# Retention head, tail, accumulator banks and attention steps reordered in a four-layer decoder trunk

### Which function is being tuned?

```python
D_MODEL = 1024; SEQ = 2048; DEPTH = 4; MEM_LEN = 256; RET_HEADS = XA_HEADS = 4; D_FF = 4096
for i in range(DEPTH):                      # mixers: retention, gMLP, short conv, retention
    kind, j = i % 3, i // 3
    hn = rms_norm(h, norm_mix_g[i])
    if kind == 0:
        mix = retention_mixer(hn, positions, ret_w_in[j], ret_gn_g[j], ret_w_out[j])
    elif kind == 1:
        mix = gmlp_mixer(hn, ...)
    else:
        mix = short_conv_mixer(hn, ...)
    h = h + mix
    h = h + memory_cross_attention(rms_norm(h, norm_xa_g[i]), rms_norm(mem, norm_mem_g[i]), ...)
    h = h + sq_relu_mlp(rms_norm(h, norm_ffn_g[i]), ffn_w1[i], ffn_w2[i])
return rms_norm(h, norm_f_g)

def retention_mixer(xn, positions, w_in, gn_g, w_out):
    q, k, v, g = split(xn @ w_in)           # q, k rotated by the angles of the positions
    # per chunk of 128: s = q k^T * decay; o = s v + (q R) * xi; R = R * decay + (k * zeta)^T v
    # o: group norm per head
    return (silu(g) * o) @ w_out
def memory_cross_attention(xn, mem_n, w_q, w_kv, w_o):
    # s = (xn w_q) k^T / 16, p = softmax(s), o = p v, returns o @ w_o
...
```

### What was edited?

Five groups of edits, with no arithmetic added or taken out. (1) The first two blocks of x, the parameters, positions, mask and the identity matrix are loaded in another order; the identity has its own signal; the norm of block 1 is finished inside unit 0 and those of blocks 2 and 3 one unit later than before, with the squares in halves. (2) In layer 0, the norm of the memory is taken in halves in units 4 to 11, out of a buffer that is free then; memory is stored scaled and loaded again before attention. (3) In units 14 and 15 the gate projections of unit 15, the key and value projections of attention (mk, mv) and the norms are interleaved in another order. (4) Transposes (ktr, gotr) take banks of the pool "proj" in place of "mix"; norms, mk, mv and G take other pools. (5) In attention PV starts one step later, VW is spread over six steps and the sums for the MLP norm come one step later; in the gMLP one product (gu) changes places.

```diff
@@ class Banks
-             "s": (0, 2), "t": (4,), "pv": (5, 6, 7)}
+             "s": (0, 2), "t": (4,), "pv": (5, 6, 7), "first": (0, 1, 6, 7)}
@@ xa_bufs
-        B = dict(memT=P.sb(tag + "memT", R0, (KC, MEM), F32), kT=P.sb(tag + "kT", R1, (KC, MEM), BF16),
+        B = dict(memT=P.sb(tag + "memT", R0, (KC, MEM), F32), kT=P.sb(tag + "kT", R1 + 4096, (KC, MEM), BF16),
...
+        B["mh"] = P.sb(tag + "mh", R4, (4, MEM), F32)
+        B["msq"] = P.sb(tag + "msq", R4 + 4096, (KC, MEM), BF16)
@@ class Pe
-    def ms(self, tag, tb):
+    def ms(self, tag, tb, pool):
-        pool = "proj" if tag[0] == "mix" or (tag[1] % 3 == 0 and tb < 3) else "pv"
@@ ktr
-        pb = P.ps.take(pe, "mix", g["kz"], l, u, 3).bitcast(BF16)
+        pb = P.ps.take(pe, "proj", g["kz"], l, u, 3).bitcast(BF16)
+        if l == 0 and u == 0:
+            g["id_in"].wait_ge(pe)
@@ gotr
-        pb = P.ps.take(pe, "mix", g[("goT0", "goT1")[r]], l, u, r, 1).bitcast(BF16)
+        pb = P.ps.take(pe, "proj", g[("goT0", "goT1")[r]], l, u, r, 1).bitcast(BF16)
@@ mk, mv, G
-        pb = P.ps.take(pe, "proj", g["k_out"], l, m)[:, 0:MEM]
+        pb = P.ps.take(pe, "all" if l % 3 else "proj", g["k_out"], l, m)[:, 0:MEM]
@@ class Dve
+    def mi_half(self, l, i):
+        P, dve, g, B = self.P, self.e, self.g, self.P.xa[l]
+        if i:
+            g["m_inv"].wait_ge(dve, l)
+        else:
+            g["mem_in"].wait_ge(dve, "half", 2)
+        for c in range(4):
+            ins = dve.tensor_tensor(out=B["mh"][:, c, :], in0=B["mh"][:, c, :], in1=B["minv"], op=ALU.mult)
+        g["mi"].then_inc(ins, i)
@@ drive_rt, the head
     if l == 0:
         E.trig(l, 1)
-        norm_a(E, mix, 1)
     else:
-        norm_b(E, mix, 3)
+        norm_b(E, mix, 3, "proj")
     for c4 in range(4):
         E.vproj(l, 0, c4, "rg")
     if l == 0:
-        norm_b(E, mix, 1)
+        norm_a(E, mix, 1)
+        E.angles(l, 2)
+        E.trig(l, 2)
...
         E.sco(l, u, 1)
+        if l == 0 and u < 3:
+            norm_b(E, mix, u + 1, "r0")
@@ drive_rt, in each unit
-        if u < 14:
-            E.vproj(l, n, 0, "rg")
+        if u == 14:
+            norm_a(E, xa, 0)
+        E.vproj(l, n, 0, "rg")
...
-        if u < 14:
-            E.vproj(l, n, 3, "rg")
-    norm_b(E, xa, 0)
+        E.vproj(l, n, 3 if u < 14 else 1, "rg")
     E.ktr(l, 15)
+    E.vproj(l, 15, 2, "rg")
     E.on(l, 14)
-    E.vproj(l, 15, 0, "rg")
     E.sco(l, 15, 0)
-    E.vproj(l, 15, 1, "rg")
+    norm_b(E, xa, 0, "proj")
+    E.vproj(l, 15, 3, "rg")
     E.sco(l, 15, 1)
+    E.mk(l, 0)
+    E.mk(l, 1)
     E.go(l, 14)
     E.state(l, 15, 0)
     E.out(l, 15, 0)
     E.sco(l, 15, 2)
-    E.vproj(l, 15, 2, "rg")
-    E.gotr(l, 14, 0)
-    E.stat(l, 15, 0)
+    E.mk(l, 2)
+    E.mk(l, 3)
     E.state(l, 15, 1)
     E.out(l, 15, 1)
+    E.gotr(l, 14, 0)
...
+    E.mk(l, 6)
+    E.mk(l, 7)
+    E.on(l, 15)
     for m in range(4):
-        E.mk(l, m)
-    E.on(l, 15)
+        E.mv(l, m)
+    E.go(l, 15)
     for m in range(4, KC):
-        E.mk(l, m)
-    norm_a(E, xa, 2)
-    E.go(l, 15)
-    for m in range(KC):
         E.mv(l, m)
-    norm_b(E, xa, 2)
     E.gotr(l, 15, 0)
@@ drive_xa
-    for n in range(21):
+    done = (0, 3, 6, 9, 12, 14, 16)
+    for n in range(22):
...
-        if n >= 5:
-            tb, q = divmod(n - 5, 4)
+        if n >= 6:
+            tb, q = divmod(n - 6, 4)
             E.PV(l, tb, q * 2)
             E.PV(l, tb, q * 2 + 1)
...
+        if late and n == 6:
+            norm_b(E, xa, 2, "pv")
+            norm_a(E, xa, 3)
+        if n == (8 if late else 6):
+            norm_b(E, xa, 3, "pv")
@@ prog_sp
-    load_x(0)
+    load_x(0, 0)
     g["par_in"].then_inc(...)
     g["one_in"].then_inc(...)
-    g["one_in"].then_inc(sp.dma_start(out=P.IDENT, in_=T["ident_bf"][:, :]), by=16)
...
+    load_x(0, 1)
+    load_pos(0)
+    landed(P, sp, ("rv", 0, 0))
+    load_pos(1)
+    load_x(1, 0)
+    load_x(1, 1)
+    load_mask(0)
+    load_pos(2)
+    g["id_in"].then_inc(sp.dma_start(out=P.IDENT, in_=T["ident_bf"][:, :]), by=16)
```

More of the change, by code:

```diff
@@ L440, in none @@
         return
[L442 to L444 removed]
+    sq = raw = xn = inv = angles = memnorm = gn = trig = mem_inv = mem_sq = stat = go = nrm = gln = conv_y = kzc = on = gm_wm = sq_last = sq_half = mi_half = none
+    def ms(self, tag, tb, pool):
         P, pe, g = self.P, self.e, self.g
[L446 removed]
         pb = P.ps.take(pe, pool, g["ms"], tag, tb)
@@ L452, in ms, with ss @@
         g["ss"].then_inc(ins, tag, tb)
-    def ss(self, tag, tb):
+    def ss(self, tag, tb, pool):
         P, pe, g = self.P, self.e, self.g
-        pb = P.ps.take(pe, "pv", g["ln"], tag, tb)
+        pb = P.ps.take(pe, pool, g["ln"], tag, tb)
         g["sq"].wait_ge(pe, tag, tb)
@@ L463, in ss_last @@
         P, pe, g = self.P, self.e, self.g
-        pb = P.ps.take(pe, "pv", g["ln"], tag, 3)
+        pb = P.ps.take(pe, "all", g["ln"], tag, 3)
         for c in range(KC):
@@ L488, in vproj @@
         wv = slot_view(P, (which, l, h), KC, 512)
-        pb = P.ps.take(pe, "proj", g[which + "_o"], l, u, c4)
+        pb = P.ps.take(pe, "first" if u == 0 and which == "rv" else "proj", g[which + "_o"], l, u, c4)
         g["raw"].wait_ge(pe, ("mix", l), tb)
@@ L582, in mv @@
         wv = slot_view(P, ("xv", l, m // 4), KC, 512)
-        pb = P.ps.take(pe, "proj", g["v_out"], l, m)[:, 0:MEM]
+        pb = P.ps.take(pe, "all" if l % 3 else "proj", g["v_out"], l, m)[:, 0:MEM]
         for k in range(KC):
@@ L592, in G @@
         wq = slot_view(P, ("xq", l, hp), 4, D)
-        pb = P.ps.take(pe, "proj", g["Go_out"] if m % 2 else g["G_out"], l, hp, m)
+        pb = P.ps.take(pe, "all" if l % 3 else "proj", g["Go_out"] if m % 2 else g["G_out"], l, hp, m)
         for hh in range(2):
@@ L742 @@
     ms = raw = xn = ss = angles = memnorm = proj = mem_ss = rwo = stat = go = nrm = sco = state = mv = PV = w2 = none
-    gs = gwo = cwo = conv_y = gln = kzc = gn = VW = gm_wm = ss_last = none
+    gs = gwo = cwo = conv_y = gln = kzc = gn = VW = gm_wm = ss_last = mi_half = none
     def sq(self, tag, tb):
@@ L751, in sq, with sq_half @@
         P.sqlast = (tag, tb)
-        if tag == ("mix", 0) and tb == 0:
-            g["sq"].then_inc(act.activation(out=P.SQ[:, 0:4, :], in_=P.HT[:, 0:4, tsl(tb)], func=AF.Square), "first")
-            g["x_inb"].wait_ge(act)
+        if tag == ("mix", 0) and tb < 2:
+            g["sq"].then_inc(act.activation(out=P.SQ[:, 0:4, :], in_=P.HT[:, 0:4, tsl(tb)], func=AF.Square), "first", tb)
+            g["x_inb%d" % tb].wait_ge(act)
             g["sq"].then_inc(act.activation(out=P.SQ[:, 4:8, :], in_=P.HT[:, 4:8, tsl(tb)], func=AF.Square), tag, tb)
             return
+        if tag == ("xa", 0) and tb == 0:
+            g["mi_out"].wait_ge(act, 0)
         g["sq"].then_inc(act.activation(out=P.SQ, in_=P.HT[:, :, tsl(tb)], func=AF.Square), tag, tb)
+    def sq_half(self, tag, tb, i):
+        P, act, g = self.P, self.e, self.g
+        if i == 0:
+            g["x_in%d" % tb].wait_ge(act)
+            g["ss"].wait_ge(act, *P.sqlast)
+            P.sqlast = (tag, tb)
+        key = (tag, tb) if i else ("half", tb)
+        g["sq"].then_inc(act.activation(out=P.SQ[:, i * 4:i * 4 + 4, :], in_=P.HT[:, i * 4:i * 4 + 4, tsl(tb)], func=AF.Square), *key)
     def sq_last(self, tag):
@@ L848, in gotr, with mem_sq @@
                                              scale=P.col("ret_gn_g", (l // 3) * 16 + h * 4 + ec)), l, u, r, e2)
-    def mem_sq(self, l):
+    def mem_sq(self, l, i):
         P, act, g, B = self.P, self.e, self.g, self.P.xa[l]
-        g["mem_in"].wait_ge(act, l)
-        g["m_sq"].then_inc(act.activation(out=B["memn"], in_=B["memT"], func=AF.Square), l)
+        g["mem_in"].wait_ge(act, "half", i)
+        g["m_sq"].then_inc(act.activation(out=B["msq"][:, i * 4:i * 4 + 4, :], in_=B["mh"], func=AF.Square), i)
     def mem_inv(self, l):
@@ L960, in none @@
         return
-    sq = inv = trig = mk = T = ss = mem_ss = state = vproj = out = mem_inv = mem_sq = ktr = on = gm_mask = w1 = gu = sq_last = ss_last = none
+    sq = inv = trig = mk = T = ss = mem_ss = state = vproj = out = mem_inv = mem_sq = ktr = on = gm_mask = w1 = gu = sq_last = ss_last = sq_half = none
     def raw(self, tag, tb):
@@ L970, in raw @@
             for c in range(KC):
-                if tag[1] == 0 and tb == 0 and c == 4:
-                    g["x_inb"].wait_ge(dve)
+                if tag[1] == 0 and tb < 2 and c == 4:
+                    g["x_inb%d" % tb].wait_ge(dve)
                 ins = dve.tensor_scalar(out=P.XN[:, c, tsl(tb)], in0=P.HT[:, c, tsl(tb)], scalar1=P.col("g_mix", tag[1] * KC + c), scalar2=None, op0=ALU.mult)
@@ L1296, in norm_a, with norm_b @@
         E.raw(tag, tb)
-def norm_b(E, tag, tb):
+def norm_b(E, tag, tb, pool="all"):
     if raw_norm(tag):
-        E.ms(tag, tb)
+        E.ms(tag, tb, pool)
     else:
-        E.ss(tag, tb)
+        E.ss(tag, tb, pool)
         E.inv(tag, tb)
@@ L1318, in drive_rt @@
         E.trig(l, 0)
```

(110 more changed lines are left out.)

53 lines of the change are left out of this document (17 added, 36 removed).

### What does the profiler show before the change?

How to read it: one execution, slowest core, us unless ns; L and a number is a source line. 1 busy time by engine, 2 the same in 40 slices (tenths; PEclk the granted TensorE clock), 3 DMA queues, 4 the chain that set the end, 5 groups by cost and what they waited for, 6 DMA issues and landing times.

```text
span 4471.8 us, 64014 instructions; the slowest of 8 cores (4464.1 to 4471.8 us)
## 1 busy us (share of the span) xinstructions
PE 4300.7 (96%) x22092; PEld 2029.2 (45%) x22092; DVE 2106.3 (47%) x4186; ACT 1785.8 (40%) x2880; POOL 174.5 (4%) x192
## 2 busy tenths in 40 slices
PE   6999989999999999999999989999999999899998
PEld 2444444444444445444444444444444444444444
DVE  5666666322257263541116656222266666751113
ACT  3444445433342131463332225433444445453334
POOL 0000000000000001000000010000000000000000
PEclk9999989999999999999999999999999999999999
DMA  6232152122235648402222161122213222502212
GB/s 155 43 57 42 30 97 36 23 38 38 38 59 65 87 62 105 70 3 40 40 41 39 29 99 25 31 38 38 39 34 57 43 53 43 95 1 38 38 29 76
DMA packets 216710, 225.65 MB, mean 50 GB/s; under 512 B 53840, under 2 KB 173904, under 8 KB 215888
## 3 DMA queue, kind: packets, MB, share of 16 engines
q0 software_dynamic: 199616, 180.37, 27.5%
q1 hardware_dynamic: 16784, 41.19, 2.7%
HBM read 390.36 MB, written 11.53 MB: 90 GB/s over the span
## 4 chain that ended last, share of the span: by engine, by line
PE 84%; DVE 8%; issue 4%; ACT 3%; DMA 1%; DVEq 0%; ACTq 0%; SPq 0%; POOLq 0%
PE ps L656 20%; PE ps L646 19%; PE ps L493 6%; PE ps L558 5%; PE ps L481 4%; PE ps L636 4%; PE ps L728 4%; PE ps L700 4%; PE ps L671 4%; PE ps L710 3%; PE ps L618 3%; DVE ra_A L1062 1%; PE ps L681 1%; DVE ra_B L1063 1%; ACT rc_kz L812 1%
## 5 line engine op out<-in xcount | busy, mean ns | idle before, releaser
L1014 DVE TENSOR_TENSOR hT<-ps,hT 128x512 f32<-128x512 f32 x960 | 655.9, 690 | 1672.9 <-PE ps L656 1298.1
L646 PE MATMUL ps<-xn,w 128*128 128x512 bf16 x4096 | 889.3, 379 | 5.7 <-ACT inv L773 5.7
L656 PE MATMUL ps<-f_h,w 128*128 128x512 bf16 x4096 | 888.6, 379 | 2.0 <-ACT inv L773 2.0
L906 ACT ACTIVATE f_r<-ps 128x512 f32<-128x512 f32 x512 | 305.4, 597 | 860.1 <-PE ps L646 859.1
L646 PEld LDWEIGHTS ps<-xn,w 128*128 128x128 bf16 x4096 | 401.0, 98 | 490.9 <-issue 9.2
L656 PEld LDWEIGHTS ps<-f_h,w 128*128 128x128 bf16 x4096 | 400.4, 98 | 485.0 <-issue 2.9
L493 PE MATMUL ps<-w,xn 128*128 128x512 bf16 x2048 | 479.2, 383 | 5.3 <-DMA w<-ret_w_in 2.7
L910 ACT ACTIVATE f_h<-f_r 128x512 bf16<-128x512 f32 x512 | 322.3, 629 | 52.0 <-ACT f_r L906 3.0
L757 ACT ACTIVATE sq<-hT 128x4096 bf16<-128x4096 f32 x50 | 180.7, 3615 | 294.4 <-DVE hT L1014 293.7
L493 PEld LDWEIGHTS ps<-w,xn 128*128 128x128 bf16 x2048 | 195.7, 99 | 224.0 <-issue 16.5
L822 ACT ACTIVATE rc_Rbf<-ps 128x1024 bf16<-128x1024 f32 x120 | 122.9, 1024 | 307.1 <-PE ps L537 307.1
(11 more groups left out here) (153 smaller groups left out, 3925.2 us busy)
## 6 DMA issues: line engine op xcount, KB each, us to landing
w<-ffn_w POOLq DMA_DIRECT2D x64, 1024.0 KB, 9.6
w<-gmlp_w_in POOLq DMA_DIRECT2D x24, 1024.0 KB, 8.9
w<-ret_w_in POOLq DMA_DIRECT2D x16, 1024.0 KB, 13.5
w<-xa_w_kv POOLq DMA_DIRECT2D x16, 1024.0 KB, 9.3
ra_cs<-cs_scr SPq DMA_DIRECT2D x28, 512.0 KB, 3.3
w<-gmlp_w_out POOLq DMA_DIRECT2D x16, 768.0 KB, 8.0
hT<-xT SPq DMA_DIRECT2D x8, 1024.0 KB, 10.4
w<-ret_w_in POOLq DMA_DIRECT2D x16, 512.0 KB, 12.2
```

The source lines that it names most:

```text
L646: ins = pe.matmul(pb, lhsT=wv[:, k, csl(mi % 4)], rhs=P.XN[:, k, tsl(tb)], start=(k == 0), stop=(k == KC - 1))
L656: ins = pe.matmul(pb, lhsT=wv[:, k % 4, csl(m)], rhs=B["h1"][:, k, tsl(tb)], start=(k == 0), stop=(k == KC - 1))
L1014: g["add"].then_inc(dve.tensor_tensor(out=dst, in0=P.ps.at(g["add"], *key), in1=dst, op=ALU.add), *key)
```

### How long did it take before?

| | |
|---|---|
| Time, median of 3 runs | 4891.19 us (4474.36 to 5011.5) |
| Profiled execution | 4473.39 us |
| Its span on the slowest core | 4471.8 us (all cores 4464.1 to 4471.8) |
| TensorE matmul busy | 4300.7 us, 96% |
| VectorE busy | 2106.3 us, 47% |
| ScalarE busy | 1785.8 us, 40% |
| Chain that ended last | TensorE 84%, VectorE 8%, issue 4%, ScalarE 3%, DMA 1% |
| Granted clock, mean per core | 0.990 to 0.991 |

### What was predicted before the run?

TensorE was taken to bound the kernel almost everywhere; loads 1, head 12, banks 11, tail 26 and attention 5 us sum to 55 us, from 4474 to 4419 us, 8 times in 10 between 4388 and 4458 us.

### Did it help?

The edit saved 3.0% of the run time.

The changed kernel takes 4345 us (4344.82, 4345.22 and 4345.82) beside 4474 us before: a ratio of 0.970, 95% interval 0.968 to 0.972, so 129 us less.

The account below looks back on a forecast made before the run.

Parts of the forecast that it names:

- The bound: Whole kernel: TensorE busy 4300.7 of 4471.8 us, so at most its 171 us of waiting and low clock after waits can be won.
- The banks: Retention units: scores wait 13.7 us and transposes 9.0 us over the single bank "mix"; half taken, 11 us.
- the four banks' load: Banks of "proj": they would carry more once transposes move there, so only half of the waits was taken.
- The tail: Layer 0 from 560 to 660 us, and layer 3 alike: idle time and low clock, two times 26 us, half taken, 26 us.
- The head: Start of the kernel: 15.9 us load wait, 10.6 us wait for block 1's squares, about 6 us low clock; 1 + 12 us won.
- 12 us of norm and clock: Head: the 10.6 us wait for block 1's squares goes and about 6 us low clock behind it; 12 of 17 us taken.
- The first wait: Head: TensorE's 15.9 us wait for loads stays, since x and weights bound it; given 1 us.
- The MLP and most of the gMLP and the convolution: Feed-forward layers and most of gMLP and convolution: TensorE fully busy, so they stay as they are.
- Attention: Attention: transposes wait 9.9 us for the softmax; a later PV and spread VW save perhaps 5 us.
- The wait named in the forecast: Attention: the transposes' 9.9 us wait for the softmax, to be cut by later PV and spread VW.
- The strongest way to a slower kernel: Projections wait for four slow ScalarE evictions, 1 us in each of 32 units, tail only 10 us, head nothing: about 4496 us.

### Why was the prediction wrong in size?

The change made the kernel 129 us faster (4474 to 4345 us, ratio 0.970); 55 us (4419 us, at best 4388) had been forecast. Direction and kind were right: TensorE's work stayed and its waits went. The main cause is that dependent steps on TensorE, the engine that bounds the kernel, no longer wait: the bank that they take is free when they come, or independent products stand in front of them. The largest part is the move of the transposes off the single bank that the scores use (37 us when made alone, 46 us when undone alone), the next the order of the last two retention units (40 us). Four groups of edits show it, by what each costs when it alone is undone: the banks of the transposes 46 us, the order of the last two retention units 40 us, the bank pools of layers 1 and 2 22 us, the attention steps 10 us; the place of the first norms costs another 10. Their sum, 128 us, is close to 129 in part by luck: the load order, the early norm of the memory and the gMLP's moved product were not undone alone, and parts overlap, as the 37 and 46 us of the transposes' banks show.

**The bound: at most TensorE's 171 us of idle time and what low clock costs it.** Right. Of the 129 us at most 32 are clock: its mean on the slowest core rose from 0.990 to 0.997, and (1 - 0.990) x 4472 = 45 us of lost clock became (1 - 0.997) x 4344 = 13. Low clock costs nothing while the engine waits. By that core's record it was busy at half clock for 63.5 us before and for 16.4 us after, so about 24 us are clock and the rest is waits.

**The banks, mis-sized at 11 us: the largest miss.** For moving the transposes to the projections' four banks the forecast took the 13.7 us and 9.0 us that the list of waits gives to the shared bank, and then half of them, for fear of the four banks' load. Alone, on the kernel before, the same edit gave 37 us (4437.8 us); undone on the changed kernel it cost 46 us (4391.6 us). Two things were wrong. The halving had no row behind it: the projections, which now share their four banks with the transposes, show no wait on them beyond 1.7 us. And the listed waits are too short: a matmul of 512 columns has a row of 0.379 us, while 16 of them take 3.62 us, so the next starts after (3.62 - 0.379) / 15 = 0.216 us. A wait shows as idle time only beyond those 0.16 us, and for 128 columns it is much the same (8 transposes 0.61 us with rows of 0.22, one each 0.056). 59 waits of 22.7 us in sum cost 22.7 + 59 x 0.16 = 32 us, and the second transpose group of a unit starts 0.43 us after the product ahead of it where 0.21 us is the spacing without a wait, which the list does not show: 0.2 us in each of 30 units, 6 us. That gives an estimate of 38 us, and 37 were measured.

**The tail, mis-sized at 26 us.** For the new order of the last two retention units the forecast counted 26 us of idle time and lost clock per layer and again took half, 26 us in all. From the key transposes of unit 14 to the first attention scores, layer 0 went from 112.8 to 86.8 us and layer 3 from 103.8 to 87.8: 42 us, of which the transposes' banks alone gave 3 us. Putting the old order back cost 40 us (4385.0 us), 18.2 and 15.3 of them in these two stretches. The mechanism was right: key and value products that need nothing from the unit fill the steps between its dependent ones. Almost a third is clock and not wait: busy for 90.9 us at 0.89 and 85.7 us at 0.93, TensorE lost 10.0 + 6.0 us; at 0.98 over 79.8 us twice it loses 3.2, so 13 of the 42 us.

**The head, near in size by luck.** 12 us of norm and clock were forecast, from moving the norm of block 1 into unit 0; the stretch to unit 3 gave 15.8 us, of which the transposes' banks alone gave 4.1 when put into the kernel before. But TensorE's 10.6 us wait, forecast as one for the squares of block 1 held up behind ScalarE's gate evictions, had another cause, and the order on ScalarE was the other one: sines, squares, gate evictions. ScalarE was idle 12.39 us at the sines of block 1, since VectorE waited 11.57 us for its positions, queued behind x and the mask; the squares (3.60 us) and the gate evictions only stood behind. With the norm put back in its old place and the positions still early, that wait was 0.5 us, though the kernel was 10 us slower. The load order was not undone alone, so that the early positions removed the wait is read from the two traces. The first wait, said to shrink by 1 us, grew by 3.5 (15.9 to 19.4 us): the second half of x now comes behind two other loads.

**The MLP and most of the gMLP and the convolution, forecast to stay as they are: wrong by 24 us.** Layers 1 and 2 with the MLP ahead of them went from 2446.0 to 2415.0 us, 31 us, of which the attention of the two layers has 6.6 and the rest 24. The forecast put at nothing waits of 0.4 to 2.7 us, in 200 us stretches in which TensorE was busy for 186 to 188 us. 10.2 us lie in the convolution's output stretch. There one pool turns through all eight banks for the output products and another through four for keys and values. With sums and keys both outside the turn of eight, output products land on a bank whose key or value product has not been evicted yet: 8 waits, 81.9 us for the stretch before, 82.7 us with both pools put back. Either pool alone in its new form breaks it (71.8 and 72.3 us). That both must be put back was measured; that the step of one turn against the other is the reason follows from the count of banks over the calls, which gives output product and key or value the same bank in just the eight places where the trace has the waits. Of the rest 7.4 us lie in the gMLP layer up to attention's first product (5.7 come back with both pools put back) and 2.6 us in each MLP (1.2 come back). For what is left no run shows the cause.

**Attention, forecast at 5 us, gave 10.** From the first scores to the MLP the four layers gave 1.8 + 3.6 + 3.0 + 1.5 = 9.9 us. With the old steps put back (the second product one step earlier, VW in five batches) the kernel took 4355.5 us, 10 us more, or 8 us as a mean over the cores. The wait named in the forecast, the transposes' for the softmax, did not shrink: it went from 9.9 to 19.7 us. What went are the waits of the second product for x_pT (8.2 us) and of VW for its banks (10.1 us), and with the old steps they came back (8.1 and 7.5 us), while the wait for the softmax fell to 10.0. So in the new order the waiting stands at the transposes, and the steps behind them add none.

**The strongest way to a slower kernel,** projections waiting for the transposes' evictions in the four banks, 4496 us, did not happen: from 189 to 494 us, some nine units, no wait of TensorE is listed at all.

### What carries over to other kernels?

Add about 0.16 us to each listed wait of a pipelined TensorE (row length less the spacing of starts) before summing, and don't halve a term without a row that says why. Two results with different readers should not share one single PSUM bank inside a repeated unit; two pools that turn through overlapping banks have to be checked against each other over the whole repetition, since moving either one out of step can free 10 us or cost them. Where an engine in order stands in front of its evictions, follow the chain to the first thing that it waits for: here a 256 KB load of positions, not the squares in front of which it seemed to stand.

### What did the runs show of the hardware that was not expected?

That low clock follows waits was in the forecast's sum. Two things were not in it: each listed wait costs 0.16 us more than it reads, as worked out above, and a single wait of a few us is enough to halve the clock. In the kernel before, TensorE waits 4.91 us, up to 599.8 us, and the pairs of products behind it run at half the clock (TensorE's timeline, start us and us):

```profile
599.81 0.37 PE L510 MATMUL ps<-rb_qT,rb_kT 128*128 128x128 bf16 x2 [4.91 <-DVE re_sT L1086]
599.98 1.06 PE L523 MATMUL ps<-rc_v,rc_kz 128*128 128x512 bf16 x2
...
601.68 0.63 PE L537 MATMUL ps<-rc_v,re_sT 128*128 128x512 bf16 x1
...
605.27 0.59 PE L523 MATMUL ps<-rc_v,rc_kz 128*128 128x512 bf16 x2
```

The pair's last row is 0.63 us long at half clock and 0.38 at full, so the second starts 0.43 us after the first, against 0.21. The Trainium skill, page "TensorE: Matmul & The Clock Gate", section "Wait — 56ns, not 53.3ns?", has 426.7 and 215.7 ns for 512 columns at 1.2 and 2.4 GHz; the trace agrees, with 0.43 and 0.216 us. In the tail of layer 0 this put about 10 us on top of the waits (90.9 us busy at a mean clock of 0.89), one reason why taking away waits there gave more than their own length. The waits of 0.3 to 0.5 us in the steady units did not: from 206.5 to 521.3 us, with 18 of them, the clock stands at 1.00.
